# Matmuls that nobody reads, at the front and around the transposes of the mix norm

**Profiler page.** The page is one execution under the profiler, slowest core; times in us unless marked ns, Lnnn a source line. Parts: engine busy times, 40 slices in busy tenths (PEclk is TensorE's granted clock), DMA queues, the critical chain, the costliest instruction groups (busy, mean ns, idle before and its releaser), DMA issues.

```text
span 383.9 us, 5113 instructions; the slowest of 8 cores (382.3 to 383.9 us)
## 1 busy us (share of the span) xinstructions
PE 366.2 (95%) x1792; PEld 261.1 (68%) x1792; DVE 319.5 (83%) x488; ACT 265.1 (69%) x370; POOL 55.9 (15%) x106
## 2 busy tenths in 40 slices
PE   1999999999999999999999999999989999999993
PEld 1888878888888888866655668665655555655562
DVE  2898406789889699979899999899888999989983
ACT  4974431676373665369998997987787878788771
POOL 0008200232132142049200000000000000000010
PEclk9999999999999999999999999999969999999998
DMA  6996532302001912199999987999999999999840
GB/s 185 347 308 214 180 113 109 110 2 109 0 2 70 295 76 108 45 281 308 341 325 343 342 301 249 303 337 360 301 329 347 331 347 347 333 359 346 302 172 29
DMA packets 15075, 89.31 MB, mean 233 GB/s; under 512 B 2030, under 2 KB 2414, under 8 KB 4938
## 3 DMA queue, kind: packets, MB, share of 16 engines
q1 hardware_dynamic: 14266, 85.50, 66.3%
q0 software_dynamic: 784, 3.49, 2.8%
HBM read 87.08 MB, written 1.90 MB: 232 GB/s over the span
## 4 chain that ended last, share of the span: by engine, by line
PE 81%; ACT 6%; issue 6%; DVE 4%; DMA 1%; POOL 1%; SPq 0%; DVEq 0%; ACTq 0%; POOLq 0%
PE bank L1411 32%; PE bank L1349 20%; PE gra L1561 8%; PE bank L1288 6%; PE gra L1288 3%; PE gix L1288 3%; ACT wh L544 3%; PE bank L1441 1%; PE gra L1387 1%; PE gix L1387 1%; DMA raw<-in_w 1%; PE bank L1374 1%; PE gra L1466 1%; ACT conv_mem L716 1%; ACT whs L544 1%
## 5 line engine op out<-in xcount | busy, mean ns | idle before, releaser
L336 DVE TENSOR_TENSOR wl<-raw,wh 128x1024 fp32r<-128x1024 f32 (+1 forms) x56 | 62.1, 1143 | 19.1 <-ACT wh L544 19.1
L544 ACT ACTIVATE wh<-raw 128x1024 fp32r<-128x1024 f32 (+1 forms) x56 | 53.1, 990 | 22.4 <-PE bank L1349 16.8
L1411 PE MATMUL bank<-wh,turned 128*66 128x512 f32 x168 | 54.6, 408 | 0.9 <-DVE turned L1183 0.9
L1349 PE MATMUL bank<-xgh,wh 128*128 128x512 f32 x96 | 39.3, 409 | 0.0
L1349 PE MATMUL bank<-xgh,wl 128*128 128x512 f32 x96 | 37.5, 390 | 0.0
L1349 PE MATMUL bank<-xgl,wh 128*128 128x512 f32 x96 | 37.4, 390 | 0.0
L1411 PEld LDWEIGHTS bank<-wh,turned 128*66 128x66 f32 x168 | 23.4, 142 | 16.9 <-issue 2.8
L1411 PE MATMUL bank<-wl,turned 128*66 128x512 f32 x84 | 34.0, 404 | 0.0
L1411 PE MATMUL bank<-whs,turned 128*66 128x512 f32 x104 | 32.6, 394 | 0.0
L336 DVE TENSOR_TENSOR wls<-raw,whs 128x1024 fp32r<-128x1024 f32 x24 | 28.3, 1218 | 4.2 <-ACT whs L544 4.2
L544 ACT ACTIVATE whs<-raw 128x1024 fp32r<-128x1024 f32 x24 | 24.1, 1052 | 9.0 <-PE gix L1288 3.7
(11 more groups left out here) (282 smaller groups left out, 885.7 us busy)
## 6 DMA issues: line engine op xcount, KB each, us to landing
raw<-in_wts SPq DMA_DIRECT2D x36, 1024.0 KB, 11.0
late<-in_wts SPq DMA_DIRECT2D x14, 1024.0 KB, 11.8
xt<-in_wts SPq DMA_DIRECT2D x13, 1024.0 KB, 13.6
V<-in_wts SPq DMA_DIRECT2D x7, 1024.0 KB, 14.3
vv<-in_wts SPq DMA_DIRECT2D x3, 1024.0 KB, 15.1
xt<-in_xt SPq DMA_DIRECT2D x8, 256.0 KB, 7.3
raw<-in_w SPq DMA_DIRECT2D x8, 256.0 KB, 7.7
spare<-in_wts SPq DMA_DIRECT2D x2, 1024.0 KB, 8.6
```

Source lines behind the costliest of these rows:

```text
L336: return eng.tensor_tensor(l[:, c0:c1], raw_unit(u)[:, c0:c1], h[:, c0:c1].bitcast(F32), SUB)
L544: act(split_halves(u)[0][:, c0:c1], raw_unit(u)[:, c0:c1], AF.Copy).then_inc(E("hi_ready"), 1)
L1349: o = mm(main_bank(i), w[:, cols], x[:, k], start=k == 0 and n == 0, stop=k == KT - 1 and n == 2)
L1411: o = mm(bank[0:M], x[:, k], w[:, kk * width:(kk + 1) * width], start=start and kk == 0 and n == 0, stop=stop and kk == 3 and n == 2)
```

**Starting point.**

| what | value |
|---|---|
| time, median of 3 runs | 385.41 us (384.95 to 387.85) |
| time of the profiled execution | 385.63 us |
| its span, slowest core | 383.9 us |
| TensorE busy | 366.2 us (95%) |
| VectorE busy | 319.5 us (83%) |
| ScalarE busy | 265.1 us (69%) |
| GpSimd busy | 55.9 us (15%) |
| TensorE's share of the chain that ended last | 81% |

**Computes.**

```python
xn = _rmsnorm(x, n_mix_pre)
proj = xn @ w_in                        # q, fp, iv, og, lx, ly, ga, gb
...                                     # out_a (HGRN2), out_b (RG-LRU)
merged = sigmoid(ga) * out_a + sigmoid(gb) * out_b
x = x + _rmsnorm(merged @ w_o, n_mix_post)
hn = _rmsnorm(x, n_ffn_pre)
gate, up = split(hn @ w_fi, 2)
x = x + _rmsnorm((silu(gate) * up) @ w_fo, n_ffn_post)
```

**Patch.** At the front VectorE sets `ones`, waits for that, and copies it into the first 640 columns of `whs`, a buffer that is not used for weights until unit 2. TensorE then runs 17 matmuls of 128x128 by 128x512 from there into `banks[7]`. ScalarE waits for the last of them before it splits unit 2. Behind `end_states()` come 2 matmuls of 128x66 by 128x512 with operands from `xoh` into `banks[5]`, and 3 more behind the transposes of the second half. Nothing reads what these 22 matmuls write.

```diff
@@ scalar
+            eng.wait_ge(E("warm_done"), 1)
             high(2)
             high(3)
             scales()
@@ vector
-            ch.link(eng.memset(ones[:], 1.0))
+            ch.then_wait(eng.memset(ones[:], 1.0))
+            cp(whs[:, 0:512 + P].rearrange("p (n t) -> p n t", t=P), ones[:].unsqueeze(1).to_broadcast([P, 5, P])).then_inc(E("warm_ready"), 1)
             eng.memset(eps[:], EPS).then_inc(E("eps_ready"), 1)
@@ tensor
+            def keep_busy(n, bank, still, moving):
+
+                for _ in range(n):
+                    o = mm(bank, still, moving, start=True, stop=True)
+                return o
+
+            eng.wait_ge(E("warm_ready"), 1)
+            keep_busy(17, banks[7], whs[:, 512:512 + P], whs[:, 0:512]).then_inc(E("warm_done"), 1)
             for part in range(2):
                 values(0, part)
@@ tensor
+            def fill(n):
+                keep_busy(n, banks[5][0:M], xoh[:, 0], xoh[:].rearrange("p k t -> p (k t)")[:, 0:512])
+
             end_states()
+            fill(2)
             for half in range(2):
                 eng.wait_ge(E("ml_ready"), 2)
                 turn_half(X1, "x1_ready", half + 1, half, "x1t_done")
+            fill(3)
```

**Effect.** Faster: a run takes 0.68% less time than it did.

| | before | after |
|---|---|---|
| time, median of 8 executions each | 385.44 us | 383.44 us |
| ratio after / before, 95% interval | | 0.9932 (0.9909 to 0.9955) |
| profiled execution: time | 385.63 us | 382.98 us |
| profiled execution: spans of the 8 cores | 382.3 to 383.9 us | 380.1 to 380.9 us |
| TensorE's mean granted clock, by core | 0.986 to 0.994 | 0.996 to 0.999 |

The ratio is 2.6 us of 385.44 (1.7 to 3.5 us): faster, by less than 1%. The difference of the two medians, 2.0 us, lies within that interval.

What follows compares the result with a forecast made beforehand. TensorE was taken to set the end, busy for 95% of the span. The front's 1.6 us plus 2.7 us behind the transposes, less 0.2 for fillers, gave 4.1 us off 385.4: 381.4 us, range 380.4 to 384.2.

Steps and rivals of the forecast that it cites:

- within 1%: Whole kernel: time within 1% of the kernel before, chance 0.54, against 0.42 for faster and 0.04 for slower by over 1%.
- The front was to give 1.6 us: Kernel start: eight slow real matmul starts took 3.44 us and would take 1.84 us at the steady pace, saving 1.6 us.
- The steps to it: Kernel start: 17 matmuls, eight slow, take about 5.5 us and end near 7.5 us, before real work at 8.26 us.
- The stretch behind the transposes was to give 2.7 us less 0.2 for the fillers: Behind the transposes: 14 matmuls take 5.93 us where 3.2 is expected, 2.7 us lost; fillers sticking out cost 0.2 us.
- TensorE does not wait for weights later: After both places of the change: TensorE has no later wait for weights, so the gain was expected to last.
- The fear that short fillers would not hold the clock: Behind the transposes: five short fillers may not hold the clock, leaving only the front's 1.6 us, about 383.8 us.
- The slower case: Both places: the 17 stay slow, delay the front 1 us, clock lost again, slow fillers add 1.5 us: about 387.9 us.

**Why the prediction was right in direction and main mechanism, and its gain too large.**

The time was forecast at 381.4 us, 4.1 us under the kernel before, in a range of 380.4 to 384.2; it came at 383.44, 2.0 us lower by the medians and 2.6 us by the ratio (0.9932, 0.9909 to 0.9955). The chances put most on "within 1%", which is where it fell, though the forecast itself lay just beyond it. Below, the front is the stretch to the end of the first 96 real matmuls, the 17 are the matmuls that nobody reads at its start, and the fillers are the 2 and 3 around the transposes. Numbers by core are from one profiled execution of each kernel.

The main cause of the gain is TensorE's pace at both places: matmuls of 512 columns start 0.23 us apart where they started 0.43 us apart. Behind the transposes the granted clock of core 1 between 280 and 285 us is 1.00 where it was 0.62, a mix of 2.4 and 1.2 GHz. At the front the profile's granted clock reads 1.00 in either case, so there the level is read from the spacing: 0.43 us is the spacing that core 1 shows behind the transposes before the change, between 283 and 285 us, at a granted clock of 0.50. With the front's 17 alone the kernel was 1.6 us faster than before; with the fillers alone and one matmul in place of the 17, 0.6 us, while 7 to 13 slow real matmuls at the front were back.

Step by step:

- **The front was to give 1.6 us. The size held: 1.50 us on the mean of eight cores, 1.6 us of time with the front alone. The steps to it did not.** The 17, eight of them slow, were to take 5.5 us, end near 7.5 us and be done before the first split weights. They took 5.53 to 7.02 us by core, because 7 to 14 of them were slow, and held up ready work by up to 0.95 us; real work started 0.55 us later on the mean (8.27 against 7.71). On the other side the loss to be won was larger: before, 6 to 12 real matmuls by core were slow (the next start 0.40 us or more later), and core 1, on which the forecast rested, had only 7. The 96 matmuls of the front take 21.80 us on the mean where they took 23.86. Two errors, 0.55 us less and 0.5 us more, cancel; that the size came out is luck.
- **The stretch behind the transposes was to give 2.7 us less 0.2 for the fillers. This is the term that was mis-sized: it gave 1.11 us.** The fillers themselves cost nothing that shows (4.59 us on core 1 from the state matmuls before the first filler to the channel mixer's first matmul, before and after). Two things took 1.5 us from the 2.6 that core 1 lost there (13.77 - 11.15). First, core 1 was among the worst: from the channel mixer's first matmul to its first hidden turn (the first transposes of its hidden rows) it took 13.77 us, the mean of the eight cores was 13.05, and with the clock held and no wait it takes 11.15 (measured with VectorE's making of these rows moved, as told below), so there were 1.9 us to win on the mean, not the 2.6 of core 1. Second, 0.8 us of that did not come, as TensorE now reaches the first hidden turn before VectorE has made the rows for it: they stand behind low parts of two later units, and TensorE waits 0.62 us behind the end of its last matmul, which is 0.8 us behind the moment at which the next could have started. With VectorE making these rows between two half units the stretch took 11.13 to 11.17 us in place of 11.94, and the kernel was 3.3 us faster than before in place of 2.6 (the two intervals overlap; TensorE's end came 0.7 us earlier, about 0.6 of it from this).
- **"TensorE does not wait for weights later" held, but it was the wrong question.** The new wait was for rows that VectorE makes out of TensorE's own results, and a list of the waits of before can't hold a wait that a faster TensorE causes.
- **The fear that short fillers would not hold the clock did not come true**: with fillers, all eight cores took 11.93 to 11.95 us there, with 17 matmuls at the front and with one; without fillers they took 11.94 to 13.88 us. Whether fewer would do was not measured.
- **The slower case did not happen**: no core kept its low pace through all 17, though core 1, with 14 of them slow, came near it.

That the slow stretch differs in length from core to core fits the Trainium skill: its page "TensorE: Matmul & The Clock Gate", in "Part 1: The HAM clock gate (the "warmup" mystery)", says that the low clock is the default which activity releases, and that the number of cold matmuls changes from run to run of the same kernel. This case's traces agree that the number varies: 6 to 12 slow starts on the eight cores of a single execution before the change.

Open stays what the best number of matmuls at the front is. With 12, five of six cores had no slow real matmul, and one, idle for 1.88 us between, had eight; its times decide nothing. Open is also what lets some cores keep the clock behind the transposes without fillers.

**What to carry to other kernels.**

Where TensorE bounds the kernel and the spacing of equal matmuls is double that of the steady part, matmuls that nobody reads, put into time in which it would wait anyway, gave back the difference here; their cost is what runs past the arrival of real work, so compare their end with that arrival on every core. Read such a loss on all cores and not on the one that the profile's page shows: it differed by 1.3 us from core to core here. And when one engine is made faster, look at what the others have queued ahead of the next thing it needs: here one reordering on VectorE was worth about 0.6 us.

**What the runs showed of the hardware that was not expected.**

- On one execution with the 17 matmuls but without the fillers, the granted clock fell to 0.50 on five cores and stayed at 1.00 on three, at the same program and with the same work of TensorE in the stretch before (0.87 us busy in 2 us on a core of each kind).
- Before the change the clock fell behind the transposes although TensorE of core 1 was never idle for longer than 0.86 us there: it ran 16 matmuls of 128 columns in 2.05 us and eight transposes of 66 columns. The Trainium skill's page "TensorE: Matmul & The Clock Gate", section "HAM oscillation — how this bites in real kernels", speaks of idle gaps of TensorE as what lets the clock fall; here it fell, to 0.62 on the mean of 280 to 285 us, with only short gaps before it and small matmuls between them.
- The granted clock's record reads 1.00 over the first slow matmuls of the kernel, at 0.43 us of spacing. There only the spacing tells. With 12 matmuls at the front, where the pace of one core doubled and then halved again, the record does read 0.50 for the same spacing (9 to 12 us).
